# Retention: a unit's gate placed ahead of the newest unit's statistics on VectorE, and the output tile's chunks placed one unit later on TensorE

### What is the reference?

```python
def retention(q, k, v):            # 8 heads, dk 128, dv 256, 512 tokens
    scores = einsum('nbhid,nbhjd->nbhij', qc, kc) * decay_mask
    intra = einsum('nbhij,nbhje->nbhie', scores, vc)
    ...
    o = (intra + inter)
    mu = mean(o, axis=-1)
    var = mean(square(o - mu), axis=-1)
    return (o - mu) * rsqrt(var + EPS)

o = retention(rope(q), rope(k), v).reshape(b, s, RET_WIDTH)
y = (o * silu(gate)) @ w_out_a     # 2048 x 1024
```

### What was edited?

On VectorE the gate of unit U - 3 moves from behind the mean and variance of unit U to ahead of them. On TensorE the six matmuls of the output projection move from the end of a head's unit 0 to its unit 1, between that unit's values and the transposes of the unit two back. No instruction is added or taken away.

```diff
             for h in range(H):
                 for i in range(NB):
                     ret_values(h, i)
+                    if h >= 2 and i == 1:
+                        out_part(0, (2 * (h - 2), 2 * (h - 2) + 1))
                     if NB * h + i >= 2:
                         ret_transpose(NB * h + i - 2)
                     if i == 1 and h + 1 < H:
                         ret_scores(h + 1)
-                    if h >= 2 and i == 0:
-                        out_part(0, (2 * (h - 2), 2 * (h - 2) + 1))
...
                 o = banks[U % 2][:, 0:256]
                 p = U % 2
+                if U >= 3:
+                    ret_gate(U - 3)
                 dve.wait_ge(ro_done, U + 1)
                 chain(V.bn_stats(bst[:, 8 * p:8 * p + 6], o))
                 V.bn_aggr(bst[:, 16 + 2 * p:18 + 2 * p], bst[:, 8 * p:8 * p + 6]).then_inc(r_var, 1)
-                if U >= 3:
-                    ret_gate(U - 3)
                 dve.wait_ge(r_std, U + 1)
```

### What did one profiled run look like?

The page is one execution under the profiler, slowest core; times in us unless marked ns, Lnnn a source line. Parts: engine busy times, 40 slices in busy tenths (PEclk is TensorE's granted clock), DMA queues, the critical chain, the costliest instruction groups (busy, mean ns, idle before and its releaser), DMA issues.

```text
span 2349.1 us, 32345 instructions
## 1 busy us (share of the span) xinstructions
PE 2306.0 (98%) x11370; PEld 1858.3 (79%) x11370; DVE 1264.6 (54%) x2670; ACT 994.4 (42%) x1665; POOL 1015.8 (43%) x908
## 2 busy tenths in 40 slices
PE   7999999999999999999999999999999999999998
PEld 4778878888888887887788888888888877788767
DVE  8675685743445367567676443315540163185684
ACT  7454455343433244544534444423142354333473
POOL 3452223454444453423145444445554434455472
PEclk9999999999999999999999999999999999999999
DMA  9632134323226344213442223223222221222210
GB/s 350 240 113 72 47 125 153 126 90 104 93 78 242 110 182 152 81 37 110 142 161 78 102 89 107 74 99 115 99 98 89 93 91 36 90 90 90 90 46 37
DMA packets 51846, 259.57 MB, mean 110 GB/s; under 512 B 6352, under 2 KB 16080, under 8 KB 26128
## 3 DMA queue, kind: packets, MB, share of 16 engines
q1 hardware_dynamic: 50576, 249.63, 30.6%
q0 software_dynamic: 1152, 8.39, 0.9%
HBM read 249.47 MB, written 7.34 MB: 109 GB/s over the span
## 4 chain that ended last, share of the span: by engine, by line
PE 80%; issue 10%; POOL 4%; DVE 3%; ACT 2%; DMA 1%; SPq 0%; POOLq 0%; DVEq 0%; ACTq 0%
PE bank L750 22%; PE bank L752 22%; PE bank L751 22%; POOL w_lo L603 4%; PE bank L1006 3%; PE bank L914 1%; PE bank L1011 1%; PE bank L1261 1%; PE bank L1048 1%; PE bank L903 1%; PE bank L889 1%; PE bank L1250 1%; DMA ada_early<-w_ada 1%; PE bank L1415 1%; PE bank L864 0%
## 5 line engine op out<-in xcount | busy, mean ns | idle before, releaser
L603 POOL TENSOR_TENSOR w_lo<-w_raw,w_hi 128x512 fp32r<-128x512 f32 (+2 forms) x732 | 878.3, 1232 | 1164.0 <-ACT w_hi L1467 778.9
L750 PE MATMUL bank<-h_hi,w_hi 128*128 128x512 f32 x1616 | 645.4, 399 | 2.8 <-POOL w_lo L647 2.0
L752 PE MATMUL bank<-h_hi,w_lo 128*128 128x512 f32 x1616 | 630.4, 390 | 0.0
L751 PE MATMUL bank<-h_lo,w_hi 128*128 128x512 f32 x1616 | 629.4, 389 | 0.0
L750 PEld LDWEIGHTS bank<-h_hi,w_hi 128*128 128x128 f32 x1616 | 303.8, 188 | 69.4 <-issue 8.3
L752 PEld LDWEIGHTS bank<-h_hi,w_lo 128*128 128x128 f32 x1616 | 303.3, 188 | 64.7
L751 PEld LDWEIGHTS bank<-h_lo,w_hi 128*128 128x128 f32 x1616 | 303.9, 188 | 58.9 <-issue 1.0
L1467 ACT ACTIVATE w_hi<-w_raw 128x2048 fp32r<-128x2048 f32 (+2 forms) x108 | 189.8, 1758 | 276.1 <-PE bank L752 255.2
L2376 DVE SCALAR_TENSOR_TENSOR cv<-bank,par,cv 128x511 f32<-128x511 f32 (+1 forms) x176 | 131.7, 749 | 213.5 <-ACT cv L1737 200.5
L1472 ACT ACTIVATE w_hi<-w_raw 128x2048 fp32r<-128x2048 f32 x68 | 129.9, 1910 | 125.5 <-PE bank L752 117.0
L1737 ACT ACTIVATE cv<-bank,par 128x512 f32<-128x512 f32 x88 | 68.3, 779 | 233.7 <-PE bank L752 232.0
(11 more groups left out here) (381 smaller groups left out, 3847.9 us busy)
## 6 DMA issues: line engine op xcount, KB each, us to landing
w_raw<-w_stream SPq DMA_DIRECT2D x150, 1024.0 KB, 4.9
w_raw<-w_down SPq DMA_DIRECT2D x32, 704.0 KB, 4.1
ada_mid<-w_ada SPq DMA_DIRECT2D x20, 1024.0 KB, 5.1
ada_last<-w_ada SPq DMA_DIRECT2D x12, 1024.0 KB, 4.8
ada_early<-w_ada POOLq DMA_DIRECT2D x8, 1024.0 KB, 15.7
ada_late<-w_ada SPq DMA_DIRECT2D x8, 1024.0 KB, 6.4
bias_in<-bias_scratch SPq DMA_DIRECT2D x16, 256.0 KB, 3.1
bias_in<-bias_scratch SPq DMA_DIRECT2D x16, 192.0 KB, 2.7
```

The costliest lines, as they stand in the source:

```text
L603: ins = nc.gpsimd.tensor_tensor(w_lo[r][:, part], w_raw[r][:, part], w_hi[r][:, part].bitcast(fp32), ALU.subtract)
L750: nc.tensor.matmul(out, w[0][:, cols], xh, start=first, stop=False)
L751: nc.tensor.matmul(out, w[0][:, cols], xl, start=False, stop=False)
L752: return nc.tensor.matmul(out, w[1][:, cols], xh, start=False, stop=last)
```

### How long did it take before?

| what | before |
|---|---|
| median of three timed runs | 2352.99 us |
| the profiled execution's own time | 2350.91 us |
| its span in the trace | 2349.1 us |
| TensorE busy (matmul) | 2306.0 us, 98% |
| VectorE busy | 1264.6 us, 54% |
| ScalarE busy | 994.4 us, 42% |
| GpSimd busy | 1015.8 us, 43% |
| the 32 units' values, first to last in the trace | about 1893 to 1965 us |
| of 1932 to 1942 us: TensorE, VectorE, ScalarE busy | 9.72, 7.32, 5.03 us |
| granted TensorE clock | 0.997 of full speed |

### Faster or slower?

About level: a run takes 0.18% more time than it did.

| what | before | after |
|---|---|---|
| median of 22 runs each | 2352.31 us | 2357.15 us |
| ratio, 95% interval | | 1.0018 (1.0012 to 1.0025) |
| span of the profiled execution | 2349.1 us | 2356.3 us |
| TensorE busy in the span | 2306.0 us, 98% | 2308.7 us, 98% |
| TensorE busy, 1942 to 1952 us | 9.72 of 10 us | 8.94 of 10 us |

What follows compares the result with a forecast made beforehand. The prediction took TensorE to bound the stage, busy 9.72 of every 10 us. Heads 2 to 6 paying 4.1 us, saved gate wait included, and head 7 paying 0.2 summed to +4.3 us: 2357.3 us, range 2354.7 to 2359.5.

Steps and rivals of the forecast that it cites:

- A head pays 0.82 us: Heads 2 to 6, second unit: values wait for `on`, output matmuls end at 1932.79 instead of 1931.97; 4.1 us in all.
- The last head costs only 0.2 us: Head 7, no next scores: moved matmuls fill its last values' existing wait for ScalarE; put at 0.2 us.
- A gate (VectorE's product) of 0.41 us fits ahead of the statistics: VectorE, before the last unit's statistics: it idles 0.58 us, so the 0.41 us gate delays nothing.
- The transposes' wait for the gate: TensorE at six head changes: transposes of a head's third unit stand 0.28 us, 1.7 us in all, which goes.
- The strongest way to a clearly slower kernel: VectorE: the gate does not fit ahead of the statistics and holds them 0.4 us in six heads too; 2359.7 us.
- the other way out: TensorE, second units: values did not have to wait for `on`, so only the 1.7 us would come back; 2351.3 us.

### Why was the prediction right?

The prediction said 2357.3 us (2354.7 to 2359.5), which is 4.3 above the median that it had of the kernel before, 2352.99; measured were 2357.15 us, 4.8 above 2352.31. The mechanism was the predicted one, and its sum was 0.3 us short of the 4.63 that the retention stage lost (from the first standard deviation to the last low part, 74.70 us before, 79.33 after). That the two times meet within 0.15 us is luck: single executions after the change spread from 2352.4 to 2358.6 us.

**Main cause.** The six output matmuls used to fill the time in which TensorE waits for ScalarE to write the last normed unit of a head (`on`) and so to free its PSUM bank. Moved behind the values of the next head's second unit, which need this bank, they fill nothing: TensorE stands 1.06 us in each of heads 2 to 7 and does the matmuls, 1.4 us, afterwards. A head takes 10.27 us instead of 9.45. The 0.82 us between them is what is left of two terms. From the transposes ahead of the hole to the values behind it, it is 1.44 us from start to start (1931.85 to 1933.29), and 0.14 from such transposes to the next matmul where nothing waits (1934.30 to 1934.44 with the gate moved alone), so the hole costs 1.30; the gate's wait that went gives back 0.49. With the matmuls moved alone, the retention stage was 4.25 us longer (the kernel's time 1.0016 of before); with the gate moved alone it was 2.54 us shorter (0.9985); with both, 4.63 us longer (1.0018). With three of the six matmuls put back, the hole was 0.36 us and the head 9.56 us. With the write of the normed unit made 0.53 us earlier and TensorE's list untouched, the hole was 0.53 us, the stage 3.72 us shorter than with the full change, and the kernel's time 1.0001 of before.

The prediction's steps, one by one:

- *A head pays 0.82 us, in heads 2 to 6.* Right: 10.27 less 9.45 is 0.82. The prediction took the end of the write of `on` as unmoved, 0.14 us from there to the values, 1.10 for the values, and the matmuls behind them. After the change the write ends 1.97 us after the start of the statistics, as before, and the values start 0.14 us later. Five heads make 4.1 us.
- *The last head costs only 0.2 us, since the moved matmuls fill a wait that it already had.* Right: from the end of the last values of head 6 to that of head 7 it took 8.11 us (1961.95 to 1970.06), against 7.94 (1956.49 to 1964.43); 0.17 more. The hole of 1.06 us is there too, and the 0.41 us that TensorE stood ahead of its last values is gone. The prediction put the 0.2 and did not work it out, so its size is partly luck.
- *A gate (VectorE's product) of 0.41 us fits ahead of the statistics (mean and variance), in 0.58 us of VectorE's idle time.* Right from the second head's end on: the statistics start as soon as the values are there, with 0.23 us to spare. Wrong at one place that the sum passed over: the very first gate, ahead of the statistics of the fourth unit (unit 3). There VectorE is not idle, and the gate ran 1901.45 to 1901.87 with the statistics behind it at 1901.79; the second unit of head 1 came 0.33 us later against the stage's start (1903.89 - 1895.88 against 1902.56 - 1894.88). This third of a microsecond, 4.1 and 0.17 make 4.6, the 4.63 of the stage.
- *The transposes' wait for the gate is 0.28 us in six heads, 1.7 in all.* Mis-sized: it was worth 0.49 us in a head, 2.9 in all, as the kernel with the gate alone showed. The 0.28 was idle time behind a matmul's modelled end; from the start of the values to that of the transposes it was 0.95 us with the wait and 0.50 without. The sum did not suffer, since it went by the end of the write of `on` and had the saved wait inside: behind the new hole the gate's place no longer matters. That is also why the two halves do not add: -2.54 and +4.25 would be +1.7 us.
- *The strongest way to a clearly slower kernel, statistics held by the gate in six heads too,* 2359.7 us, did not come about; it happened once, as told. Nor did the other way out, values that need not wait for `on`, 2351.3 us: they waited 1.06 us in six heads.

The Trainium skill, page "PSUM — Partial Sum Buffer", section "PSUM bank collisions raise a hardware error", says that a TensorE write and a ScalarE or VectorE access to one bank on the same partitions must not overlap, even in different columns. By that, the columns that a unit leaves unused in its bank would not free the values from this wait; no run here shows it.

### What carries over to other kernels?

Before work is moved in an in-order list, look at what its old place covers: here 1.4 us of matmuls stood exactly where TensorE otherwise stands for 1.06 us, waiting for a chain of 1.97 us on VectorE and ScalarE, from the start of the statistics to the end of the write of `on`. Find the next wait behind the one that is removed, since two waits on one stretch hide each other, and changes that are bundled should be tried one at a time: the half that moved the gate was worth 2.5 us by itself and cost 0.4 us beside the other half (4.63 us more in the stage with both, 4.25 with the matmuls alone). To price such a wait, go from start to start of the instructions on both sides and take off their spacing where they do not wait.

### What did the runs show that was not expected?

The listed idle time of TensorE can be much less than what goes when the wait goes: 0.28 us listed, 0.45 gained between the values and the transposes, because a pipelined matmul's recorded duration (0.67 us for the pair) reaches past the point where the next instruction may start (0.50 us, with the gate moved alone). TensorE's busy time over the whole span does not show the loss either: it is 98% in both kernels, and it even rose, from 2306.0 to 2308.7 us, as these two pages' rows show, before and after:

```profile
PE 2306.0 (98%) x11370; PEld 1858.3 (79%) x11370; DVE 1264.6 (54%) x2670; ACT 994.4 (42%) x1665; POOL 1015.8 (43%) x908
```
```profile
PE 2308.7 (98%) x11370; PEld 1859.7 (79%) x11370; DVE 1263.9 (54%) x2670; ACT 991.4 (42%) x1665; POOL 1015.7 (43%) x908
```

The Trainium skill, page "Perfetto Trace Analysis", section "Identifying the Most-Contended Engine", calls the busy share of matmuls no good measure of how close a kernel is to its limit, because matmuls are pipelined. These traces agree: the stage lost 4.63 us and the share stayed at 98%. But 4.63 us are 0.2% of the span, which a share in whole per cent cannot show; in a window of the stage the loss does show, with TensorE busy 85.72 us of 1890 to 1980 before and 81.14 after.

The profiled executions differed by up to 5.5 us outside the stage, where all these kernels are the same (2271.5 us with the gate alone, 2277.0 with the full change). This is the granted clock, which stands at 2.4 GHz but for a few short stretches at 1.2 GHz (0.50 of full speed from 40 to 45 us before). With the gate moved alone, and with the matmuls moved alone, it did not fall until the last 10 us. When the starts of the same matmuls are compared with the execution of the gate alone, the others fall behind at their stretches of low clock, and by less than 0.3 us in all elsewhere outside the stage:

| stretch, us | whose clock fell there (mean of the 10 us with the lowest) | how much later its matmuls are behind it |
|---|---|---|
| 30 to 50 | before and full change (0.66), three matmuls put back (0.71), `on` written earlier (0.83) | 0.9, 1.1, 0.5, 1.3 us |
| 810 to 820 | before, full change, `on` written earlier (0.83) | 1.6 us each |
| 1100 to 1110 | full change (0.83) | 1.1 us |
| 1250 to 1270 | before (0.91) | 0.35 us |
| 2260 to 2280 | full change (0.87), three matmuls put back (0.83) | 1.65 us each |

So the full change had 1.0 us more of this than the kernel before ahead of the stage, and 1.65 behind it. In the stage the clock is 1.00 in all six, which is why the stage carries the comparison. Why the clock falls in one execution and not in another stays open: before, TensorE was busy 17.86 us from 20 to 40 us, ahead of the first fall, and 17.85 with the gate alone, where no fall followed.
